# A hybrid decoder block on 8 cores: first weight chunks behind the token tiles, a first unit in halves, transposes ahead of the gate products, and earlier read-backs

## The chip, the cores and the metric

The kernel runs on 8 cores of one Trainium2 chip. Each core works on one of the 8 sequences with its own copy of the weights; nothing is exchanged between cores. The metric is device time in microseconds (us) of the slowest core. TensorE is called PE, VectorE DVE, ScalarE ACT, GpSimd POOL and SyncE SP.

## The reference, cut to what matters

```python
def mixer(xn, ...):
    b_gate, c_gate, h_a, glu_val, glu_gate = split(xn @ w_in)
    y_a = b_gate * causal_depthwise_conv(c_gate * h_a, conv_a_w)      # 3 taps
    g = glu_val * sigmoid(glu_gate)
    z = causal_depthwise_conv(g, conv_b_w) + conv_b_bias              # 31 taps
    y_b = silu(layer_norm(z, ln_b_gain, ln_b_bias))
    return concat(y_a, y_b) @ w_out

h = concat(meta_tokens, x)                     # 16 + 2048 tokens of 1024
h = h + rms_norm(mixer(rms_norm(h, g0)), g1)
h = h + rms_norm(swiglu(rms_norm(h, g2)), g3)  # inner width 2816
return h[:, 16:, :]
```

## The kernel before, in words

The 2048 tokens are 16 tiles of 128 (numbered 1 to 16, x tile 0 being the meta tokens) and 4 groups of 512. The channels of the gated convolution (512) are 4 blocks of 128. A **unit** m is block m % 4 of token group m // 4; 16 units make up the GLU stage.

**How a tile of x gets to PE.** SP loads the tile (`load_x`, line 327; its index i is the tile's number less one, so tiles 5 to 8 are i = 4 to 7). ACT squares and sums it (`x_sq`, 650) and takes ln and exp of the sum (`x_rs`, 656 and 659; from the second group on, once for four tiles). DVE multiplies by the scale and the gain (`x_norm`, 841), PE transposes it (`x_tr`, 407), DVE copies it from PSUM into `xnT` (`x_copy`, 851). The table `X_AT` (213) says in which unit each of these steps of the groups 1, 2 and 3 stands: squares in X_AT and X_AT + 1, `x_norm` in X_AT + 1, transposes and copies in X_AT + 2 and X_AT + 3 (all four in X_AT + 2 for the second group).

**A unit.** PE makes the value product (`glu_v`) and the gate product (`glu_g`), 8 matmuls of 512 columns each (line 400 in `proj`); in the first four units the 16 meta tokens too (448). ACT takes the sigmoid of the gate (673), DVE multiplies into `gt` (868). The weights are 8 chunks in the space of `w_out` (tile `sb_w_out`), each a DMA from POOL's queue (`load_bchunk`, 231) that casts f32 to bf16: 512 KB are read, 256 KB written. Chunks 2c and 2c + 1 are block c's.

**The 31 taps** run on PE, three units behind (`AHEAD`, `conv`, 465: 32 matmuls), from four shifted copies of the product. SP writes `gt` to a scratch tensor `gd` in HBM (`write_g`, 347) and reads three of the copies back (`read_g`, 358), POOL makes the fourth (`copy_g`, 278). SP's queue is in order: in unit m `write_g(m)`, then `read_g(m - 1)`, then, up to m = 7, `load_x(8 + m)`, the load of tile 9 + m.

**Behind the GLU stage** the same 16 block and group pairs run through the 3-tap branch (24 matmuls each, lines 400, 962 and 965), in which DVE and ACT also work off 16 pieces of the layer norm (951, 954 and 737). `ln_pieces(m)` (216) spreads the pieces over the steps m = 4 to 15. Then come the output projection (578), its norm (779, 782, 1025) and the feed-forward part, in two halves of 1024 tokens (lines 400 and 622).

**The start.** A matmul with a row of ones spreads the first norm's gain over the partitions (414), and ACT copies it out of PSUM (637). POOL issues chunk 0 first of all, chunk 1 once tile 2 has landed (`d_x[1]`) and the rest once tile 3 has (`d_x[2]`). SP issues tiles 1 to 4, then two small parameter loads, then, once tile 2 has landed, tiles 5 to 8.

Of the kernel before, what the change touches and what calls it, by code (L numbers as in the profile page):

```python
# [9 lines left out]
AF = mybir.ActivationFunctionType  # L10
# [25 lines left out]
def build_nc():  # L36
# [31 lines left out]
    def sem(name):  # L68
        return root.enter_context(nc.semaphore(name))
# [8 lines left out]
    gain_a = sb(root, "gain_a", [128, D], F32)  # L78
# [3 lines left out]
    banks = [root.enter_context(nc.psum_tensor("bank%d" % i, [128, 512], F32)) for i in range(8)]  # L82
# [79 lines left out]
    s_mix, s_tr2 = sem("s_mix"), sem("s_tr2")  # L162
    s_ba, s_bu, s_down = sem("s_ba"), sem("s_bu"), sem("s_down")

    s_gain, s_xsq, s_xln, s_xrs = sem("s_gain"), sem("s_xsq"), sem("s_xln"), sem("s_xrs")
    s_sig, s_sigm, s_zb, s_sq = sem("s_sig"), sem("s_sigm"), sem("s_zb"), sem("s_sq")
    s_mean, s_msq, s_lstd = sem("s_mean"), sem("s_msq"), sem("s_lstd")
    s_cact, s_tap, s_yb = sem("s_cact"), sem("s_tap"), sem("s_yb")
    s_psq, s_pstd, s_fsq, s_fstd, s_silu = sem("s_psq"), sem("s_pstd"), sem("s_fsq"), sem("s_fstd"), sem("s_silu")

    s_onesr = sem("s_onesr")
    s_xn, s_xT = sem("s_xn"), sem("s_xT")
    s_glu, s_glum, s_zs, s_zz = sem("s_glu"), sem("s_glum"), sem("s_zs"), sem("s_zz")
    s_var, s_rstd, s_ca, s_cah, s_ya = sem("s_var"), sem("s_rstd"), sem("s_ca"), sem("s_cah"), sem("s_ya")
# [38 lines left out]

    def ln_pieces(m):

        return range(max(0, (m - 4) * 16 // 12), max(0, (m - 3) * 16 // 12))

    def chunk_landed(eng, n):
        eng.wait_ge(d_w[n % NWR], 16 * (n // NWR + 1))
# [2 lines left out]
    def pool_prog(pool):  # L222
# [7 lines left out]
        def load_bchunk(j):  # L230
            pool.dma_start(out=w_out[:, j, :], in_=w_in_d[12 + j // 2 + 4 * (j % 2)]).then_inc(d_wb[j], 16)

        pool.memset(ones_row, 1.0).then_inc(s_row, 1)
        load_bchunk(0)
        pool.memset(ident_b[:, :], 1.0).then_inc(s_ident, 1)
        pool.wait_ge(s_ident, 1)
        pool.affine_select(out=ident_b[:, :], in_=ident_b[:, :], pattern=[[-1, 128]], compare_op=ALU.is_equal,
# [2 lines left out]
        for i in range(NRG):  # L240
            pool.memset(gt[i][:, 0:30], 0.0).then_inc(s_zero, 1)

        pool.wait_ge(d_x[1], 16)
        load_bchunk(1)
        pool.wait_ge(d_x[2], 16)
        for j in range(2, 8):
            load_bchunk(j)


# [73 lines left out]
    def sp_prog(sp):  # L323
        def load_x(i):
            if i >= NXS:
                sp.wait_ge(s_xn, i - NXS + 2)
            sp.dma_start(out=ystage[:, i % NXS, :], in_=x_d[i * 128:(i + 1) * 128, :]).then_inc(d_x[i % NXS], 16)

        sp.dma_start(out=grow, in_=gains_d[0:1, :]).then_inc(d_ga, 16)
        sp.dma_start(out=meta_sb, in_=meta_d).then_inc(d_meta, 16)  # L330
        for i in range(4):
            load_x(i)
        sp.dma_start(out=cw[:, :], in_=cw_d).then_inc(d_cw, 16)
        sp.dma_start(out=parT[:, :, :].rearrange("p c k -> p (c k)"), in_=par_d).then_inc(d_par, 16)
        sp.wait_ge(d_x[1], 16)
        for i in range(4, 8):
            load_x(i)


        def write_g(m):  # L340
            cc, tg = m % 4, m // 4
            sp.wait_ge(s_glu, m + 1)
            if tg == 0:
                sp.wait_ge(s_glum, cc + 1)
                sp.wait_ge(s_zero, NRG)
            c0 = 0 if tg == 0 else GOFF
# [13 lines left out]

        for m in range(NU):
            write_g(m)
            if m >= 1:
                read_g(m - 1)

            if m < 8:
                load_x(8 + m)
        read_g(NU - 1)
        sp.wait_ge(s_xn, NT + 1)
        sp.dma_start(out=gain_a[:, :], in_=gains_d[2:3, :].partition_broadcast(128)).then_inc(d_ga, 16)  # L370
        sp.dma_start(out=gain_b[:, :], in_=gains_d[1:2, :].partition_broadcast(128)).then_inc(d_gb, 16)
        sp.wait_ge(s_post, 2 * NT)
        sp.dma_start(out=gain_b[:, :], in_=gains_d[3:4, :].partition_broadcast(128)).then_inc(d_gb, 16)

        def xn2_tr(i):
            sp.wait_ge(s_fn, i + 1)
            sp.dma_start_transpose(out=xn2T[:, :, (i - 8) * 128:(i - 7) * 128], in_=xn[i % 2][:, :]).then_inc(
                d_tr[i % 2], 16)

        sp.wait_ge(s_bu, 2 * NF)  # L380
        xn2_tr(8)
        xn2_tr(9)
        for i in range(NT):
            if 10 + i < NT:
                xn2_tr(10 + i)
            if i < NT - 1:
                sp.wait_ge(s_res, 2 * i + 2)
                sp.dma_start(out=out_d[i * 128:(i + 1) * 128, :], in_=h[:, i, :]).then_inc(d_out, 16)
            else:
                for dh in range(2):  # L390
                    sp.wait_ge(s_res, 2 * i + dh + 1)
                    sp.dma_start(out=out_d[i * 128:(i + 1) * 128, dh * 512:(dh + 1) * 512],
                                 in_=h[:, i, dh * 512:(dh + 1) * 512]).then_inc(d_out, 16)
        sp.wait_ge(d_out, 16 * (NT + 1))


    def pe_prog(pe):
# [20 lines left out]
        def x_tr(n):  # L418
            pe.wait_ge(s_xn, n + 1)
            if n >= 2:  # L420
                pe.wait_ge(s_xT, n - 1)
            if n == 0:
                transpose_tile(banks[4], xn_meta, NMETA, s_xtr)
            else:
                transpose_tile(banks[4 + n % 2], xn_x[(n - 1) % 4], 128, s_xtr)

        pe.wait_ge(s_ident, 2)
        for n in range(5):
            x_tr(n)


        def glu_v(m):
            if m >= 2:
                pe.wait_ge(s_glu, m - 1)
            else:
                pe.wait_ge(s_gain, 2)
            proj(banks[m % 2], wb[2 * (m % 4)], xnT, NMETA + m // 4 * 512, 512, s_bv)

        def glu_g(m):
            if m >= 2:  # L440
                pe.wait_ge(s_sig, m - 1)
            proj(banks[2 + m % 2], wb[2 * (m % 4) + 1], xnT, NMETA + m // 4 * 512, 512, s_bg)

        def glu_meta(cc, gate, done):
            if cc >= 2:
                pe.wait_ge(s_glum, cc - 1)
            for k in range(KD):
                mm = pe.matmul(bank_meta(cc, gate), wb[2 * cc + gate][:, k, :], xnT[:, k, 0:NMETA], start=(k == 0),
                               stop=(k == KD - 1))
            mm.then_inc(done, 1)  # L450
# [15 lines left out]
                                   g4[m % NRG][:, q, 4 * k:4 * k + 512], start=(k == 0), stop=(k == NM - 1))  # L466
            mm.then_inc(s_bz, 1)

        for m in range(NU):
            cc, tg = m % 4, m // 4  # L470
            if cc == 0:
                pe.wait_ge(s_xT, 4 * tg + 5)
            if tg == 0:
                pe.wait_ge(d_wb[2 * cc], 16)
                glu_meta(cc, 0, s_bvm)
            glu_v(m)
            if tg == 0:
                pe.wait_ge(d_wb[2 * cc + 1], 16)
                glu_meta(cc, 1, s_bgm)
            glu_g(m)  # L480
            for t in range(1, NG):
                if m == X_AT[t] + 2:
                    x_tr(4 * t + 1)
                    x_tr(4 * t + 2)
                if m == X_AT[t] + 3 and t >= 2:
                    x_tr(4 * t + 3)
                    x_tr(4 * t + 4)
            if m >= AHEAD:
                conv(m - AHEAD)
            if m == X_AT[1] + 2:  # L490
                x_tr(7)
                x_tr(8)


        def ch(cc, t):
# [131 lines left out]
    def act_prog(act):  # L627
        def norm_stats(n, src, junk, np_, ss, std, done_sq, done_std):
# [1 line left out]
            act.wait_ge(done_sq, n + 1)  # L630
            act.activation(out=scol(std, np_), in_=scol(ss, np_), func=AF.Sqrt, scale=1.0 / D,
                           bias=EPS_RMS).then_inc(done_std, 1)


        for dh in range(2):
            act.wait_ge(s_gbc, dh + 1)
            act.activation(out=gain_a[:, dh * 512:(dh + 1) * 512], in_=banks[dh][:, :], func=AF.Copy).then_inc(s_gain, 1)


        def x_sq(n):  # L640
# [177 lines left out]
    def dve_prog(dve):  # L818
# [293 lines left out]
```

## Time and profile before

| | |
|---|---|
| median of 3 runs (slowest core) | 739.82 us (736.58 to 740.58) |
| the profiled execution | 736.3 us, span of its slowest core 734.8 us (core 6) |
| spans of the other cores | 729.8 to 733.8 us |
| busy share of core 6 | PE 96%, DVE 40%, ACT 32%, POOL 21% |
| from the start to the feed-forward part | 0 to 273 us, then 462 us |

Times in the trace count from the start of the span. What lies around it is 736.3 - 734.8 = 1.5 us.

### The profile page before, as it was taken

Reading aid. Unit: us, or ns where it says so; the run is one execution under the profiler, and the core shown is the slowest. Engines: PE = TensorE matmul, PEld = TensorE weight load, DVE = VectorE, ACT = ScalarE, POOL = GpSimd, SP = SyncE. Lnnn points to the kernel's source line nnn. Section 1 sums busy time; section 2 is a strip of 40 time slices with the busy share of each in tenths; the row PEclk is TensorE's granted clock in tenths of the full one; section 3 lists DMA queues with packets and bytes.
Section 4 is the critical chain, followed back from the end, with each engine's and each line's share of the span. In section 5 each row is a group of like instructions: output and inputs, shape, how many; then the busy total and the mean of one; then the engine's idle time right before and its main releaser. Section 6 shows DMA issues by size and latency. Waiting matters only on the chain.

```text
span 734.8 us, 11367 instructions; the slowest of 8 cores (729.8 to 734.8 us)
## 1 busy us (share of the span) xinstructions
PE 708.1 (96%) x3860; PEld 324.8 (44%) x3860; DVE 293.4 (40%) x487; ACT 235.2 (32%) x483; POOL 151.1 (21%) x247
## 2 busy tenths in 40 slices
PE   3989999999999999999999999999999999999996
PEld 2434444444444544444444444444444444444442
DVE  4257553489886872211211254432221221113332
ACT  5545633565446652111111143212111111112111
POOL 3666573001003322222221100000111111000000
PEclk9999999999999999999999999999999999999999
DMA  8965776145226999777764542213544544301111
GB/s 199 201 174 150 167 145 152 36 88 102 44 43 118 203 155 209 121 113 115 116 102 71 86 103 80 80 58 83 86 71 73 86 71 74 58 1 58 58 58 58
DMA packets 44826, 74.68 MB, mean 102 GB/s; under 512 B 12625, under 2 KB 20945, under 8 KB 44770
## 3 DMA queue, kind: packets, MB, share of 16 engines
q0 software_dynamic: 21600, 44.57, 37.3%
q1 hardware_dynamic: 23170, 29.38, 13.9%
q8 instruction: 32, 0.52, 0.3%
q14 instruction: 24, 0.20, 0.1%
HBM read 97.48 MB, written 10.53 MB: 147 GB/s over the span
## 4 chain that ended last, share of the span: by engine, by line
PE 88%; DVE 3%; issue 3%; ACT 2%; DMA 2%; SPq 0%; DVEq 0%; ACTq 0%
PE bank L400 58%; PE bank L622 21%; PE bank L578 6%; PE bank L465 2%; DMA sb_y<-x 1%; PE bank L407 1%; DVE sb_xnT L851 1%; ACT sb_zb L650 1%; DMA sb_g4mem<-gd 1%; DVE sb_zb L841 1%; DVE sb_gt L868 0%; ACT L656 0%; DVE sb_sq L951 0%; ACT sb_tmpA L673 0%; DVE sb_h L1025 0%
## 5 line engine op out<-in xcount | busy, mean ns | idle before, releaser
L400 PE MATMUL bank<-sb_xn2T,sb_wr 128*128 128x512 bf16 x1408 | 304.2, 379 | 0.0
L400 PEld LDWEIGHTS bank<-sb_xn2T,sb_wr 128*128 128x128 bf16 x1408 | 137.6, 98 | 166.3
L1054 DVE TENSOR_TENSOR sb_actb<-bank,sb_sring 128x512 bf16<-128x512 f32 x88 | 60.8, 691 | 238.2 <-PE bank L400 236.8
L622 PE MATMUL bank<-sb_w_down,sb_actb 128*128 128x512 bf16 x704 | 152.3, 379 | 0.0
L808 ACT ACTIVATE sb_sring<-bank 128x512 f32<-128x512 f32 x88 | 52.5, 597 | 243.2 <-PE bank L400 243.1
L622 PEld LDWEIGHTS bank<-sb_w_down,sb_actb 128*128 128x128 bf16 x704 | 68.8, 98 | 83.2
L400 PE MATMUL bank<-sb_xnT,sb_wr 128*128 128x512 bf16 (+1 forms) x448 | 85.9, 350 | 0.0
L227 POOL DMA_DIRECT2D sb_wr<-w_gate x44 | 23.2, 528 | 273.3 <-PE bank L400 273.3
L400 PE MATMUL bank<-sb_xnT,sb_w_out 128*128 128x512 bf16 x256 | 62.6, 398 | 3.2 <-DVE sb_xnT L851 3.2
L400 PEld LDWEIGHTS bank<-sb_xnT,sb_wr 128*128 128x128 bf16 x448 | 38.6, 97 | 46.5 <-issue 3.1
L278 POOL COPY sb_g4mem<-sb_gt 32x540 bf16<-32x540 bf16 x64 | 52.6, 822 | 29.2 <-PE bank L465 10.7
L578 PE MATMUL bank<-sb_w_out,sb_y 128*128 128x512 bf16 x256 | 56.9, 379 | 1.4 <-DVE sb_h L1025 1.4
L779 ACT ACTIVATE sb_sq_junk<-bank 128x512 bf16<-128x512 f32 x32 | 19.1, 596 | 108.4 <-PE bank L622 108.4
L400 PEld LDWEIGHTS bank<-sb_xnT,sb_w_out 128*128 128x128 bf16 x256 | 24.4, 101 | 36.3 <-issue 12.7
L578 PEld LDWEIGHTS bank<-sb_w_out,sb_y 128*128 128x128 bf16 x256 | 24.6, 98 | 29.9 <-issue 1.8
L227 POOL DMA_DIRECT2D sb_wr<-w_up x44 | 23.2, 528 | 65.9 <-PE bank L400 64.2
L997 DVE TENSOR_TENSOR sb_t_tok<-bank,sb_gain_b 128x512 f32<-128x512 f32 x32 | 22.0, 687 | 28.7 <-ACT sb_sq_junk L779 28.7
L465 PE MATMUL bank<-sb_g4mem,sb_w 128*32 128x512 bf16 x512 | 30.6, 380 | 1.5 <-DMA sb_g4mem<-gd 1.5
L1004 DVE TENSOR_TENSOR sb_stats<-sb_stats 128x1 f32<-128x1 f32 x16 | 2.5, 158 | 60.9 <-ACT sb_sq_junk L779 60.9
L1013 DVE SCALAR_TENSOR_TENSOR sb_h<-sb_t_tok,sb_stats,sb_h 128x512 f32<-128x512 f32 x32 | 22.6, 748 | 3.1 <-DVE sb_stats L1008 3.1
L308 POOL DMA_DIRECT2D sb_h<-x x16 | 13.9, 870 | 45.9 <-DVE sb_h L1025 45.9
L1025 DVE SCALAR_TENSOR_TENSOR sb_h<-bank,sb_stats,sb_gain_b 128x512 f32<-128x512 f32 x32 | 22.5, 746 | 1.7
(95 smaller groups left out, 458.8 us busy)
## 6 DMA issues: line engine op xcount, KB each, us to landing
sb_wr<-w_gate POOLq DMA_DIRECT2D x44, 256.0 KB, 3.5
sb_wr<-w_up POOLq DMA_DIRECT2D x44, 256.0 KB, 4.5
sb_y<-x SPq DMA_DIRECT2D x16, 512.0 KB, 6.9
sb_h<-x POOLq DMA_DIRECT2D x16, 512.0 KB, 7.9
out<-sb_h SPq DMA_DIRECT2D x15, 512.0 KB, 2.6
sb_g4mem<-gd SPq DMA_DIRECT2D x48, 135.0 KB, 3.9
sb_w_down<-w_down POOLq DMA_DIRECT2D x22, 256.0 KB, 6.6
sb_wr<-w_in POOLq DMA_DIRECT2D x12, 256.0 KB, 4.6
```

The lines of the kernel that those rows point to most:

```text
L227: pool.dma_start(out=wring[n % NWR][:, :, :].rearrange("p k e -> p (k e)"), in_=chunks[n][0]).then_inc(d_w[n % NWR], 16)
L278: pool.tensor_copy(g4[m % NRG][96:128, q, :], gt[m % NRG][32 * q:32 * q + 32, 18:18 + G4W]).then_inc(s_gc, 1)
L400: mm = pe.matmul(bank[:, 0:ncol], w[:, k, :], src[:, k, col0:col0 + ncol], start=(k == 0), stop=(k == KD - 1))
L465: mm = pe.matmul(banks[6 + m % 2][32 * q:32 * q + 32, :], w4[:, 4 * cc + q, k, :], g4[m % NRG][:, q, 4 * k:4 * k + 512], start=(k == 0), s ...
L578: mm = pe.matmul(banks[2 * (i % 3) + dh][:, :], y[:, k, i * 128:(i + 1) * 128], w_out[:, k, dh * 512:(dh + 1) * 512], start=(k == 0), stop ...
L622: mm = pe.matmul(banks[bank_d(g) + dh][:, :], actb[:, f, j * 128:(j + 1) * 128], w_down[:, f, dh * 512:(dh + 1) * 512], start=(f == 0), st ...
L779: act.activation(out=dst[:, dh * 512:(dh + 1) * 512], in_=banks[bank0 + dh][:, :], func=AF.Square, accum_out=scol(SH + 2 * i + dh)).then_i ...
L808: act.activation(out=sring[n % 2][:, :], in_=bank_a(n)[:, :], func=AF.Silu).then_inc(s_silu, 1)
L997: dve.tensor_tensor(out=t1_tok[:, cols], in0=banks[bank0 + dh][:, :], in1=gain_b[:, cols], op=ALU.mult).then_inc(s_post, 1)
L1013: dve.scalar_tensor_tensor(out=h[:, i, cols], in0=t1_tok[:, cols], scalar=scol(G_RS + i), in1=h[:, i, cols], op0=ALU.mult, op1=ALU.add).th ...
L1025: dve.scalar_tensor_tensor(out=dst[:, dh * 512:(dh + 1) * 512], in0=banks[bank0 + dh][:, :], scalar=scol(RS + i), in1=gain_b[:, dh * 512:( ...
L1054: dve.tensor_tensor(out=actb[:, f, t2 * 512:(t2 + 1) * 512], in0=bank_u(n)[:, :], in1=sring[n % 2][:, :], op=ALU.mult).then_inc(s_act, 1)
```

## The change

1. **Chunks.** Chunk 0 no longer goes out first: POOL issues it once tile 3 has landed, and chunks 1 to 7 once tile 4 has. SP issues tiles 5 to 8 once chunk 3 has landed (`d_wb[3]`), no longer once tile 2 has.
2. **The gain's copy** out of PSUM is made by DVE, no longer by ACT.
3. **The first unit** is written out: value product over tokens 1 to 256, transposes of tile 4, gate product over the same tokens, then both over tokens 257 to 512. It begins when tiles 1 and 2 are in `xnT` and chunk 0 has landed.
4. **Transposes.** From unit 1 on, a unit's transposes stand between its value and its gate product instead of behind the gate product; in unit 3, tiles 7 and 8 stand behind the gate product and ahead of `conv(0)` instead of behind it. DVE's copies of them move from behind the unit's `glu` to ahead of it (tiles 7 and 8 stay behind it).
5. **Read-backs.** From unit 8 on, `read_g(m)` follows its own `write_g(m)`; in unit 8 `read_g(7)` and `read_g(8)` both do.
6. **Layer-norm pieces.** `ln_pieces` spreads the 16 pieces over the steps 4 to 14 instead of 4 to 15.

```diff
     def ln_pieces(m):
-        return range(max(0, (m - 4) * 16 // 12), max(0, (m - 3) * 16 // 12))
+        return range(min(16, max(0, (m - 4) * 16 // 11)), min(16, max(0, (m - 3) * 16 // 11)))
@@ pool
         pool.memset(ones_row, 1.0).then_inc(s_row, 1)
-        load_bchunk(0)
...
-        pool.wait_ge(d_x[1], 16)
-        load_bchunk(1)
         pool.wait_ge(d_x[2], 16)
-        for j in range(2, 8):
+        load_bchunk(0)
+        pool.wait_ge(d_x[3], 16)
+        for j in range(1, 8):
             load_bchunk(j)
@@ sp
-        sp.wait_ge(d_x[1], 16)
+        sp.wait_ge(d_wb[3], 16)
         for i in range(4, 8):
             load_x(i)
...
         for m in range(NU):
             write_g(m)
-            if m >= 1:
+            if 1 <= m <= 8:
                 read_g(m - 1)
+            if m >= 8:
+                read_g(m)
             if m < 8:
                 load_x(8 + m)
-        read_g(NU - 1)
@@ pe
-        for n in range(5):
+        for n in range(4):
             x_tr(n)
...
+        pe.wait_ge(s_gain, 2)
+        pe.wait_ge(s_xT, 3)
+        pe.wait_ge(d_wb[0], 16)
+        glu_meta(0, 0, s_bvm)
+        first_half(0, 0, None)
+        x_tr(4)
+        pe.wait_ge(d_wb[1], 16)
+        glu_meta(0, 1, s_bgm)
+        first_half(1, 0, None)
+        pe.wait_ge(s_xT, 5)
+        first_half(0, 256, s_bv)
+        first_half(1, 256, s_bg)
+
+        for m in range(1, NU):
...
             glu_v(m)
+            for t in range(2, NG):
+                if m == X_AT[t] + 2:
+                    x_tr(4 * t + 1)
+                    x_tr(4 * t + 2)
+                if m == X_AT[t] + 3:
+                    x_tr(4 * t + 3)
+                    x_tr(4 * t + 4)
             if tg == 0:
                 pe.wait_ge(d_wb[2 * cc + 1], 16)
                 glu_meta(cc, 1, s_bgm)
+            if m == X_AT[1] + 2:
+                x_tr(5)
+                x_tr(6)
             glu_g(m)
-            for t in range(1, NG):
...
-            if m >= AHEAD:
-                conv(m - AHEAD)
             if m == X_AT[1] + 2:
                 x_tr(7)
                 x_tr(8)
+            if m >= AHEAD:
+                conv(m - AHEAD)
@@ act
-        for dh in range(2):
-            act.wait_ge(s_gbc, dh + 1)
-            act.activation(out=gain_a[:, dh * 512:(dh + 1) * 512], in_=banks[dh][:, :], func=AF.Copy).then_inc(s_gain, 1)
@@ dve
+        for dh in range(2):
+            dve.wait_ge(s_gbc, dh + 1)
+            dve.tensor_copy(gain_a[:, dh * 512:(dh + 1) * 512], banks[dh][:, :]).then_inc(s_gain, 1)
...
+                if m == X_AT[t] + 2:
+                    x_copy(4 * t + 1)
+                    x_copy(4 * t + 2)
+                if m == X_AT[t] + 3 and t >= 2:
+                    x_copy(4 * t + 3)
+                    x_copy(4 * t + 4)
             if m < 4:
                 glu_meta(m)
             glu(m)
...
-                if m == X_AT[t] + 2:
-                    x_copy(4 * t + 1)
-                    x_copy(4 * t + 2)
-                if m == (X_AT[t] + 2 if t == 1 else X_AT[t] + 3):
-                    x_copy(4 * t + 3)
-                    x_copy(4 * t + 4)
+            if m == X_AT[1] + 2:
+                x_copy(7)
+                x_copy(8)
```

## Rows read from the trace of the kernel before

**Rows 1.** Spans and granted TensorE clock of the cores, 1.000 being full speed.

```profile
core 3: 733.8 us, clock 0.997
...
core 6: 734.8 us, clock 0.996
```

**Rows 2.** Window of core 6: us, busy us (instructions) per engine, PE clock, DMA share, GB/s.

```profile
273.00:425.00 152.00, 152.00 (x706) 68.85 (x705) 31.46 (x47) 29.32 (x50) 32.38 (x60) 1.00 0.70 115
```

**Rows 3.** PE's timeline, core 6: start, us, line, tiles, count, idle before and releaser.

```profile
21.04 0.36 PE L448 MATMUL bank<-sb_xnT,sb_w_out 128*128 128x16 bf16 x8 [1.05 <-DVE sb_xnT L851]
21.25 3.57 PE L400 MATMUL bank<-sb_xnT,sb_w_out 128*128 128x512 bf16 x8
...
29.40 1.89 PE L400 MATMUL bank<-sb_xnT,sb_w_out 128*128 128x512 bf16 x8
...
40.58 1.91 PE L465 MATMUL bank<-sb_g4mem,sb_w 128*32 128x512 bf16 x32 [0.37 <-DMA sb_g4mem<-gd]
44.26 1.21 PE L407 MATMUL bank<-sb_ident_b,sb_zb 128*128 128x128 bf16 x16 [1.77 <-DVE sb_xnT L851]
46.52 5.30 PE L400 MATMUL bank<-sb_xnT,sb_w_out 128*128 128x512 bf16 x16 [1.05 <-DVE sb_xnT L851]
...
72.76 3.61 PE L400 MATMUL bank<-sb_xnT,sb_w_out 128*128 128x512 bf16 x16 [1.05 <-DVE sb_xnT L851]
...
126.28 1.91 PE L465 MATMUL bank<-sb_g4mem,sb_w 128*32 128x512 bf16 x32 [1.17 <-DMA sb_g4mem<-gd]
```

**Rows 4.** POOL's timeline at the start, core 6: issue of chunks 1, and 2 to 7.

```profile
12.42 0.58 POOL L231 DMA_DIRECT2D sb_w_out<-w_in  x1 [9.11 <-DMA sb_y<-x]
13.65 3.17 POOL L231 DMA_DIRECT2D sb_w_out<-w_in  x6 [0.65 <-DMA sb_y<-x]
```

**Rows 5.** DMA queue of POOL, window 6 to 8: packets, MB, share of 16 engines.

```profile
q0 software_dynamic: 97, 0.19, 87.2%
```

**Rows 6.** Both DMA queues in the window from 18 to 20 us (q1 is SP's).

```profile
q1 hardware_dynamic: 90, 0.32, 53.4%
q0 software_dynamic: 86, 0.16, 50.8%
```

**Rows 7.** The queue of SP from 10 to 12, and of POOL from 28 to 30.

```profile
q1 hardware_dynamic: 166, 0.62, 86.6%
```

```profile
q0 software_dynamic: 176, 0.32, 104.8%
```

**Rows 8.** DMAs under way at 13.3 to 13.5 (tile 8), and the page's part 6: us to landing.

```profile
sb_y<-x SPq DMA_DIRECT2D x1, 512.0 KB, 13.4
```

```profile
sb_wr<-w_gate POOLq DMA_DIRECT2D x44, 256.0 KB, 3.5
```

**Rows 9.** ACT's timeline, core 6: the square of tile 8.

```profile
33.11 1.06 ACT L650 ACTIVATE sb_zb<-sb_y 128x1024 bf16<-128x1024 f32 x1
```

**Rows 10.** DVE's timeline, core 6: norms of tiles 5 and 6, copies 7 and 8, norms 9 and 10.

```profile
36.30 3.04 DVE L841 SCALAR_TENSOR_TENSOR sb_xn<-sb_y,sb_stats,sb_gain_a 128x1024 bf16<-128x1024 f32 x2 [3.46 <-ACT sb_stats L659]
...
44.98 1.29 DVE L851 COPY sb_xnT<-bank 128x1024 bf16<-128x1024 bf16 x2 [0.26 <-PE bank L407]
...
59.36 2.48 DVE L841 SCALAR_TENSOR_TENSOR sb_xn<-sb_y,sb_stats,sb_gain_a 128x1024 bf16<-128x1024 f32 x2 [3.07 <-ACT sb_stats L659]
```

**Rows 11.** SP's timeline (issue of tile 16's load) and ACT's (its square), core 6.

```profile
73.31 0.38 SPq L327 DMA_DIRECT2D sb_y<-x  x1
```

```profile
80.90 1.06 ACT L650 ACTIVATE sb_zb<-sb_y 128x1024 bf16<-128x1024 f32 x1 [0.27 <-DMA sb_y<-x]
```

**Rows 12.** What core 3's and core 6's PE waited for between 110 and 226: total, times, longest.

```profile
PE bank L578 <- DVE sb_h L1025: 1.4, 1, 1.4
PE bank L465 <- DMA sb_g4mem<-gd: 1.2, 1, 1.2
```

**Rows 13.** ACT's timeline, core 6: last layer-norm piece, first square of the output projection.

```profile
218.54 0.81 ACT L737 ACTIVATE sb_y<-sb_sq,sb_parT 128x512 bf16<-128x512 f32 x1 [0.58 <-DVE sb_sq L954]
219.50 0.60 ACT L779 ACTIVATE sb_h<-bank 128x512 f32<-128x512 f32 x1
```

More of the change, by code:

```diff
@@ L163, in build_nc @@
     s_ba, s_bu, s_down = sem("s_ba"), sem("s_bu"), sem("s_down")
-    s_gain, s_xsq, s_xln, s_xrs = sem("s_gain"), sem("s_xsq"), sem("s_xln"), sem("s_xrs")
+    s_xsq, s_xln, s_xrs = sem("s_xsq"), sem("s_xln"), sem("s_xrs")
     s_sig, s_sigm, s_zb, s_sq = sem("s_sig"), sem("s_sigm"), sem("s_zb"), sem("s_sq")
@@ L169, in build_nc @@
     s_psq, s_pstd, s_fsq, s_fstd, s_silu = sem("s_psq"), sem("s_pstd"), sem("s_fsq"), sem("s_fstd"), sem("s_silu")
-    s_onesr = sem("s_onesr")
+    s_onesr, s_gain = sem("s_onesr"), sem("s_gain")
     s_xn, s_xT = sem("s_xn"), sem("s_xT")
@@ L467, in conv, with first_half @@
             mm.then_inc(s_bz, 1)
-        for m in range(NU):
+        def first_half(gate, col0, done):
+            for k in range(KD):
+                mm = pe.matmul(banks[2 * gate][:, col0:col0 + 256], wb[gate][:, k, :],
+                               xnT[:, k, NMETA + col0:NMETA + col0 + 256], start=(k == 0), stop=(k == KD - 1))
+            if done is not None:
+                mm.then_inc(done, 1)
+        pe.wait_ge(s_gain, 2)
[11 more added lines that the diff above has]
+        for m in range(1, NU):
             cc, tg = m % 4, m // 4
@@ L479, in pe_prog @@
                 glu_meta(cc, 1, s_bgm)
+            if m == X_AT[1] + 2:
+                x_tr(5)
+                x_tr(6)
             glu_g(m)
-            for t in range(1, NG):
-                if m == X_AT[t] + 2:
[L483 to L487, printed above, removed]
-            if m >= AHEAD:
-                conv(m - AHEAD)
             if m == X_AT[1] + 2:
@@ L906, in dve_prog @@
                     x_norm(4 * t + 4)
-                if m == X_AT[t] + 2:
-                    x_copy(4 * t + 1)
-                    x_copy(4 * t + 2)
-                if m == (X_AT[t] + 2 if t == 1 else X_AT[t] + 3):
-                    x_copy(4 * t + 3)
-                    x_copy(4 * t + 4)
+            if m == X_AT[1] + 2:
+                x_copy(7)
+                x_copy(8)
             if m >= AHEAD:
```

## The prediction

> **What bounds the kernel now.** I read the spans of the cores first, then windows by stage, then PE's timeline in each stage with idle time, then what ended each idle stretch. The slowest core is 6, and core 3 stands 1.0 us below it [rows 1]: what a change is worth on core 6 alone counts at most that much. From 273 us on PE never stops [rows 2]; the later windows are like it, and nothing of the change reaches there. All that can move lies before. There PE is idle in few places: until its first product at 21.04; before `conv(0)`, behind unit 3 (0.37), before tile 7's transpose (1.77) and before unit 4 (1.05); before unit 8 (1.05) and, with the same row, unit 12; before `conv(14)` (1.17) [rows 3]; before the fourth tile of the output projection (1.4, on both cores) [rows 12]. Two stretches also run slowly: unit 0's value product takes 3.57 us, against 1.89 later, and unit 4's two products 5.30 against 3.61 [rows 3]. The reader should see that all stops up to unit 12 but the first `conv` end at a DVE copy into `xnT`: the way of x's tiles, not the weights, sets each group's start.
>
> **The start (changes 1 to 3).** Chunk 0 took 87.2% of the engines for 2 us, with some at either side: 2.0 to 2.5 us of DMA time [rows 5]. Without it the tiles land about 2.0 us earlier (bounds 0 and 2.5; 2.0, as the first tile's own way into the chip doesn't shorten). Tile 3 landed when POOL went on at 13.65 [rows 4], so now at 11.65, and chunk 0 is issued at 11.95. How long that takes is not shown for such a spot: 3.5 us for a lone chunk [rows 8] gives 15.4; chunk 1, issued at 12.42 [rows 4] and moving from about 17, gives about 18.0. I take the middle, 16.7. Tiles 1 and 2 are in `xnT` by about 15.5, so the chunk ends this wait. Unit 0 then begins at 16.7 instead of 21.04, 4.3 us earlier.
>
> Is this kept? Chunks alone move 0.32 MB in 2 us [rows 7], 1.6 us for one of 0.26 MB, so chunk 3 lands at 16.7 + 3 x 1.6 = 21.5. Only then do tiles 5 to 8 go out; before the change they went out at about 12. They start moving some 2 us later, at 23.5, when chunk 4 is in (23.1) and 2.75 chunks are left. Side by side the queues move 0.32 and 0.16 MB in 2 us [rows 6], 3.3 us for a tile and 3.3 for a chunk: chunks end at 32.6 with 2.75 tiles in, and the last 1.25 tiles go alone at 0.62 MB in 2 us [rows 7], 1.7 us each: tile 8 lands at 34.7 (bounds 33.4 and 36.0 by chunk 0's two ends). Before, it was issued at 13.3 and landed 13.4 us later, at 26.7 [rows 8], long before ACT squared it at 33.11 [rows 9]. From that square to tile 5's norm on DVE at 36.30 [rows 10] are 3.2 us, so that norm now starts at 34.8 + 3.2 = 38.0, 1.7 late. The 4.3 us gained in front turn into a wait between units 3 and 4.
>
> From tile 5's norm to unit 4 DVE is busy all but 0.26 us [rows 10]: four norms, two products, four copies; the change only reorders them. Norms 5 and 6 took 3.04 us beside POOL's shifted copy, norms 9 and 10 took 2.48 without [rows 10]. POOL's copy for unit 1 will be over by 38, so I take 0.5 off (0 to 0.56). The Trainium skill, SBUF — State Buffer, section Who interferes with whom, says that such an instruction, with two SBUF inputs, fully blocks against a POOL instruction that reads SBUF. By that rule the gain is what is left of one POOL copy at each of two collisions, of the same size as the rows' difference. `conv(0)` (1.91) [rows 3] used to fill a gap, and now stands behind tile 8's transpose and beside the last copies: it ends 0.3 us after them. Unit 4 starts 1.7 - 0.5 + 0.3 = **1.5 us later** (bounds -0.1 and +2.8).
>
> **Units 6 to 12 (change 4).** Ahead of units 8 and 12 DVE is busy without a gap from the first norm (59.36 [rows 10] and, for unit 12, in the same pattern) to the last copy. Copies ahead of `glu(7)` save its 0.6 us there, but tile 10's transpose now stands ahead of the gate product of unit 6 and waits for its norm (1.2 us of idle PE that was covered), as tiles 11 and 12 do in unit 7 for the copies. Adding up in order, unit 8 starts at 72.85 instead of 72.76: **+0.1**. The stop of 1.05 [rows 3] isn't removed, it is moved. But `glu(7)` ends 1.5 us later, and on SP `write_g(7)`, `read_g(6)` and the load of tile 16 stand behind it. That load went out at 73.31, and ACT already waited 0.27 us for it at 80.90 [rows 11]. At 74.8 it lands about 1.5 us later, and with it tile 13's norm and unit 12 shift. The reordering alone would put unit 12 0.1 off; with the load it is **+1.3** (bounds 0 and 1.5). Where the queues are emptier by then it would cost nothing.
>
> **Behind unit 12 (changes 5 and 6).** `read_g(14)` goes out some 5 us earlier, so the wait of 1.17 before `conv(14)` [rows 3] goes on core 6, and core 3 has none [rows 12]: **-1.2 or 0**. SP's wait for the write's landing holds up nothing, since the next thing is `write_g` of a later unit. The layer norm ends a step earlier: ACT's last piece ran to 219.35 and pushed the first square to 219.50 [rows 13]; now ACT is free when the last product of the 3-tap branch is there, about 217.1. DVE's load stays (steps with two pieces take 5.6 us, with one 4.4, against PE's 5.2, and they now alternate, mean 5.0). The wait of 1.4 [rows 12] is gone: **-1.4**; next late is PE itself.
>
> **Sum.** Core 6: 1.5 + 0.1 + 1.3 - 1.2 - 1.4 = +0.3, 735.1; core 3: 1.5 + 0.1 + 1.3 - 1.4 = +1.5, 735.3, now the slowest. That is 0.5 us over 734.8; with the 1.5 around it 736.8 against the profiled 736.3. That execution lies 3.5 us below the median of 739.8, near the lowest of the runs, so I add the 0.5 to the median: **740.3 us, no change**.
>
> **Rivals.** (a) *The 4.3 us are kept*: tiles 5 to 8 get through beside the chunks much faster than rows 6 say, tile 8 landing by 29.5. For it: ACT is done with its earlier squares by then. Against: 6.3 MB must be read behind 14 us, at the roughly 0.32 MB/us that rows 6 and 7 give when a chunk's 0.52 MB read are counted. Unit 4 would start 4.3 + 0.5 - 0.3 = 4.5 us earlier, core 3 end at 733.8 - 4.5 + 0.1 + 1.3 - 1.4 = 729.3: 735.3.
> (b) *A part of it*: tile 8 lands at 33.0 and tile 16's load is in time. Core 3: 0 + 0.1 + 0 - 1.4: 738.5.
> (c) *Slower*: PE is idle from about 34 us to tile 5's norm at 38 and again between transposes, far more than before. Before, its clock fell to half at unit 4 after 2.8 us of stops, and cost 5.30 - 3.61 = 1.7 us on the slow cores [rows 3]. If it is at half speed for `conv(0)` too (1.9 us more) and tile 8 lands at 36.0 (1.3 more), core 3 is at +4.7: 744.5. It decides once PE's wait between units 3 and 4 is longer than `conv(0)`'s cover. The Trainium skill, TensorE: Matmul & The Clock Gate, section HAM oscillation, describes work split by DMA waits, where each burst starts at half clock again; by it this case is likelier than the rows say, which show the fall on some cores only.
> (d) *Chunk 0 out of the way brings nothing* to tiles 1 to 4, bound by their own start. All is 2 us later: 742.3.
>
> **How the numbers follow.** Forecast 0.53 (its own range 737.5 to 743), (a) 0.19, (b) 0.10, (c) 0.12, (d) 0.06. About 0.5%, 3.7 us, is what a measurement of this kernel can tell from no change: faster holds (a) and tails of (b) and the forecast, 0.26; slower (c) and tails, 0.18; within 0.56. Range 735.0 to 744.0: it cuts half of (a) and a part of (c).
>
> **What would show it.** Unit 0 starting near 16.7; SP's loads of tiles 5 to 8 at about 21.5; ACT waiting for tiles 5 to 8; unit 4 no earlier than 46.5; unit 8 and 12 starting without idle before them but with idle before transposes 10 to 16; no wait before `conv(14)` nor in the output projection. It is wrong if ACT's square of tile 8 begins before 33 us, if the first norm of tiles 13 to 16 is not late, or if the clock falls elsewhere.

## The result, and the profile after

The changed kernel is slower by half a per cent: median 741.4 us against 737.9 us for the kernel before (20 runs of each), ratio **1.0049, 95% interval 1.0038 to 1.0061**. The profiled execution's slowest core takes 738.6 us against 734.8, 3.8 us more where the sum had said 0.5. In some executions, whatever the kernel, the cores of a die run slower at a lower granted clock; the ratios, and the means over several executions below, leave these out.

Spans and granted clock of the cores after, answering to [rows 1]:

```profile
core 0: 738.6 us, clock 0.991
...
core 3: 737.5 us, clock 0.992
core 4: 733.2 us, clock 0.991
core 5: 737.2 us, clock 0.991
core 6: 736.3 us, clock 0.989
```

Core 6, on which the prediction was worked out, is 1.5 us longer than before; core 0, only the fifth longest before at 732.5, is 6.1 us longer and now the slowest. So the first thing to look at is all eight cores. From PE's and DVE's timelines of each core I took five starts. The table has their means over the 8 cores, for the two kernels and for the experiments below:

| kernel | first unit | tile 5's norm | conv(1) | conv(8) | output projection | ratio (95%) |
|---|---|---|---|---|---|---|
| before | 20.2 | 35.1 | 50.1 | 92.9 | 210.2 | 1 |
| after | 16.1 | 39.5 | 53.4 | 98.3 | 215.5 | 1.0049 (1.0038-1.0061) |
| a1_order | 19.7 | 39.8 | 55.5 | 98.7 | 216.0 | 1.0055 (1.0034-1.0077) |
| a2_reads | 20.3 | 35.5 | 50.3 | 93.5 | 212.0 | 1.0004 (0.9982-1.0025) |
| a3_pieces | 20.6 | 35.3 | 50.4 | 93.6 | 211.2 | 0.9970 (0.9952-0.9988) |
| a4_transposes | 20.9 | 35.8 | 49.6 | 95.9 | 212.4 | 1.0016 (1.0000-1.0033) |
| c1_transposes_tile16_early | 20.3 | 35.5 | 49.2 | 94.0 | 210.4 | 0.9989 (0.9975-1.0002) |
| b1_after_old_dma_order | 18.1 | 35.3 | 49.2 | 94.5 | 212.2 | 1.0011 (0.9988-1.0034) |
| b2_after_old_reads | 15.8 | 39.0 | 53.0 | 98.6 | 215.3 | 1.0058 (1.0039-1.0077) |
| b3_after_tiles_earlier | 17.0 | 37.1 | 51.4 | 97.5 | 215.3 | 1.0048 (1.0029-1.0067) |
| c2_after_fill | 15.6 | 38.8 | 52.4 | 97.9 | 216.1 | 1.0068 (1.0042-1.0094) |
| d1_pieces_tile16_early | 20.4 | 35.2 | 49.8 | 92.5 | 210.2 | 0.9964 (0.9951-0.9977) |
| d2_after_best | 16.6 | 33.7 | 47.6 | 92.0 | 208.6 | 0.9961 (0.9943-0.9979) |
| d3_transposes_pieces_tile16 | 20.4 | 35.2 | 49.0 | 93.4 | 209.9 | 0.9961 (0.9947-0.9975) |

How fine these means are can be read off entries that should agree: before, a2_reads, a3_pieces and d1_pieces_tile16_early run the same code up to unit 6, and their `conv(1)` lies between 49.8 and 50.4 us; before and a3_pieces do up to `conv(8)` too, and differ by 0.7 there. A single core is much coarser: core 3's `conv(1)` began at 51.98 before and at 47.43 in a3.

The row "after" against "before" says where the time went: 4.1 us gained at the first unit, 4.4 lost at tile 5's norm, 3.4 at `conv(1)`, 5.4 at `conv(8)`, 5.4 still at the output projection, and 4.0 at the end (mean of the eight spans), since 1.4 came back there.

PE's timeline of core 6 after, answering to [rows 3]:

```profile
14.76 0.40 PE L449 MATMUL bank<-sb_xnT,sb_w_out 128*128 128x16 bf16 x8
...
32.72 0.36 PE L449 MATMUL bank<-sb_xnT,sb_w_out 128*128 128x16 bf16 x8 [4.27 <-DVE sb_gt L899]
33.72 3.57 PE L401 MATMUL bank<-sb_xnT,sb_w_out 128*128 128x512 bf16 x8 [0.64 <-DVE sb_gt L893]
...
39.21 0.61 PE L408 MATMUL bank<-sb_ident_b,sb_xn 128*128 128x128 bf16 x8 [1.72 <-DVE sb_xn L866]
40.79 0.83 PE L408 MATMUL bank<-sb_ident_b,sb_xn 128*128 128x128 bf16 x8 [0.97 <-DVE sb_xn L866]
...
44.73 1.20 PE L408 MATMUL bank<-sb_ident_b,sb_zb 128*128 128x128 bf16 x16
45.92 1.91 PE L466 MATMUL bank<-sb_g4mem,sb_w 128*32 128x512 bf16 x32
48.08 3.40 PE L401 MATMUL bank<-sb_xnT,sb_w_out 128*128 128x512 bf16 x15 [0.25 <-issue]
```

The first unit starts 6.3 us earlier. But unit 2's products are through by 28.5, and unit 3 then waits 4.27 us, for unit 1's product on DVE. ACT's timeline shows why, first core 6, then core 0:

```profile
29.74 1.06 ACT L671 ACTIVATE sb_zb<-sb_y 128x1024 bf16<-128x1024 f32 x1 [8.31 <-DMA sb_y<-x]
...
32.13 0.59 ACT L694 ACTIVATE sb_tmpA<-bank 128x512 f32<-128x512 f32 x1
...
34.21 1.06 ACT L671 ACTIVATE sb_zb<-sb_y 128x1024 bf16<-128x1024 f32 x1 [0.43 <-DMA sb_y<-x]
```

```profile
34.59 1.06 ACT L671 ACTIVATE sb_zb<-sb_y 128x1024 bf16<-128x1024 f32 x1 [7.02 <-DMA sb_y<-x]
```

ACT stands 8.31 us in front of tile 5's square, and unit 1's sigmoid (L694), whose gate product was through at 24.6, is queued behind that square and the next; behind that stand DVE's product and PE's banks. On the eight cores this wait is 6.8 to 9.8 us. The issues on core 6, POOL's and SP's, answering to [rows 4]:

```profile
10.50 0.70 POOL L231 DMA_DIRECT2D sb_w_out<-w_in  x1 [8.29 <-DMA sb_y<-x]
12.02 3.70 POOL L231 DMA_DIRECT2D sb_w_out<-w_in  x7 [0.82 <-DMA sb_y<-x]
```

```profile
21.45 2.17 SPq L326 DMA_DIRECT2D sb_y<-x  x4
```

On core 0 chunk 0 goes out at 13.64 and the tiles at 24.55. What the queues moved on core 6, windows 24 to 26 and 28 to 30, answering to [rows 6, 7]:

```profile
q0 software_dynamic: 168, 0.31, 97.4%
q1 hardware_dynamic: 8, 0.03, 7.2%
```

```profile
q1 hardware_dynamic: 192, 0.70, 99.7%
q0 software_dynamic: 3, 0.00, 0.6%
```

Tile 5 was issued at 21.45, and until 26 SP's queue moved next to nothing: the chunks had the engines to themselves, and only then came the tiles, at 0.70 MB in 2 us.

DVE's timeline of core 6, answering to [rows 10], and PE's waits of core 6 from 110 to 226 us, answering to [rows 12]:

```profile
37.40 3.13 DVE L866 SCALAR_TENSOR_TENSOR sb_xn<-sb_y,sb_stats,sb_gain_a 128x1024 bf16<-128x1024 f32 x2 [3.83 <-ACT sb_stats L680]
```

```profile
PE bank L466 <- POOL sb_g4mem L277: 1.8, 1, 1.8
PE bank L466 <- DMA sb_g4mem<-gd: 0.8, 1, 0.8
```

The wait of 1.4 before the output projection's fourth tile is gone, on every core. New waits stand ahead of `conv(12)` and `conv(13)`.

One thing in PE's rows became faster. Unit 4's two products take 3.40 us in the kernel after on core 6, against 5.30 before [rows 3], and the granted clock over them is 1.00 against 0.68. Core 3's PE before has the same slow row, and its row after (49.72, 3.61 us) stands under experiment 7:

```profile
46.75 5.30 PE L400 MATMUL bank<-sb_xnT,sb_w_out 128*128 128x512 bf16 x16 [1.05 <-DVE sb_xnT L851]
```

From unit 4's start to `conv(1)` the eight cores take 4.7 us before and 3.5 after in the mean. It is 3.3 to 3.6 on every core of every kernel here that has change 4, a4_transposes among them, and 4.2 to 5.3 in the mean of each kernel without it. With change 4 `conv(0)` runs right in front of unit 4; without it the stops of 1.77 and 1.05 us [rows 3] stand there.

### The profile page after: what moved, and what is told of

The parts are those of the page before. It is cut to its first block, busy times and chain, and to the rows that moved or that the text cites. A ratio compares the mean times of both kernels' runs of the same rounds, so it can differ in the third digit from the quotient of the medians.

```text
span 738.6 us, 11326 instructions; the slowest of 8 cores (733.2 to 738.6 us)
## 1 busy us (share of the span) xinstructions
PE 706.1 (96%) x3802; PEld 327.9 (44%) x3876; DVE 292.4 (40%) x489; ACT 234.3 (32%) x481; POOL 147.3 (20%) x247
## 4 chain that ended last, share of the span: by engine, by line
PE 85%; DMA 7%; issue 2%; ACT 2%; DVE 2%; SPq 1%; POOL 1%; DVEq 0%; ACTq 0%; POOLq 0%
PE bank L401 54%; PE bank L648 20%; PE bank L604 7%; DMA sb_y<-x 4%; PE bank L466 2%; DMA gd<-sb_gt 1%; DMA sb_w_out<-w_in 1%; PE bank L408 1%; ACT sb_zb L671 1%; SPq L357 1%; DVE sb_xn L866 1%; POOL sb_g4mem L277 1%; ACT L677 1%; DVE sb_xnT L876 0%; DVE sb_gt L893 0%
## 5 line engine op out<-in xcount | busy, mean ns | idle before, releaser
L401 PE MATMUL bank<-sb_xnT,sb_w_out 128*128 128x512 bf16 x225 | 55.8, 390 | 2.3 <-issue 1.1
L277 POOL COPY sb_g4mem<-sb_gt 32x540 bf16<-32x540 bf16 x64 | 49.2, 769 | 26.5 <-DVE sb_gt L893 14.8
L401 PEld LDWEIGHTS bank<-sb_xnT,sb_w_out 128*128 128x128 bf16 x240 | 22.4, 100 | 30.0 <-issue 7.7
```

The lines of the kernel that those rows point to most:

```text
L277: pool.tensor_copy(g4[m % NRG][96:128, q, :], gt[m % NRG][32 * q:32 * q + 32, 18:18 + G4W]).then_inc(s_gc, 1)
L401: mm = pe.matmul(bank[:, 0:ncol], w[:, k, :], src[:, k, col0:col0 + ncol], start=(k == 0), stop=(k == KD - 1))
```

## The experiments

Ratios are to the kernel before, run in the same five rounds. "Before" and "after" name the base of an edit; the numbers of the changes are those of the diff's list.

**1. The order of the transfers alone** (change 1 on the kernel before).

```diff
-        load_bchunk(0)
...
-        pool.wait_ge(d_x[1], 16)
-        load_bchunk(1)
         pool.wait_ge(d_x[2], 16)
-        for j in range(2, 8):
+        load_bchunk(0)
+        pool.wait_ge(d_x[3], 16)
+        for j in range(1, 8):
@@ sp
-        sp.wait_ge(d_x[1], 16)
+        sp.wait_ge(d_wb[3], 16)
```

> The kernel before with change 1 alone: chunk 0 behind tile 3, chunks 1 to 7 behind tile 4, tiles 5 to 8 behind chunk 3. Theory L (late tiles cost the time): ACT waits 5 us or more for tile 5, tile 5's norm on DVE starts 1 to 7 us later than in the kernel before on every core, and the time rises by 3 to 5 us (ratio 1.004 to 1.007). Rival T (the order of the transposes costs it): the wait between units is absorbed, ratio 0.998 to 1.002.

Measured 1.0055 (743.4 us): the whole loss. ACT waits 2.8 to 6.9 us for tile 5, whose norm is 4.7 us late in the mean. The undivided first unit hardly starts sooner (19.7 against 20.2), so the earlier tiles are not even used.

**2. The old order of transfers in the kernel after** (change 1 undone in it, nothing else).

```diff
@@ pool: the lines above, back
@@ sp
-        sp.wait_ge(d_wb[3], 16)
+        sp.wait_ge(d_x[1], 16)
```

> The changed kernel with change 1 alone undone: chunk 0 first, chunk 1 behind tile 2, the others behind tile 3, tiles 5 to 8 behind tile 2. Theory L: ACT no longer waits for tile 5, tile 5's norm starts before 37 us on all cores, and the 0.55% that change 1 cost alone come back: ratio to the kernel before 0.999 to 1.000. Rival (the parts' losses overlap, since a core that waits for tiles hides the rest): 1.002 to 1.004.

Measured 1.0011 (739.2): within its interval the loss is gone. Tile 5's norm is back at 35.3 in the mean, though not before 37 on every core (39.21 on core 3). From both sides, change 1 carries the loss.

**3. Tiles 5 to 8 behind tile 4 instead of behind chunk 3** (in the kernel after). The rival to "the tiles come too late" is that the chunks would have come too late otherwise.

```diff
-        sp.wait_ge(d_wb[3], 16)
+        sp.wait_ge(d_x[3], 16)
```

> The changed kernel with one wait changed: SP issues tiles 5 to 8 once tile 4 has landed, no longer once chunk 3 has. The chunks keep their new places. Theory L (the wait for chunk 3 is the cause): tile 5 lands by 22 us, tile 5's norm starts at 35 to 37, ratio to before 0.999 to 1.001. Rival (it is the chunks that come late, whatever the tiles do): chunks 2 to 7 now share with the tiles, PE waits for chunks in units 1 to 3, ratio 1.003 to 1.005.

Measured 1.0048: as slow as the kernel after. ACT no longer waits for tile 5. In its place, PE waits for chunk 1, 2.6 to 5.4 us on the eight cores. Core 0's timeline has:

```profile
24.45 0.36 PE L449 MATMUL bank<-sb_xnT,sb_w_out 128*128 128x16 bf16 x8 [3.55 <-DMA sb_w_out<-w_in]
```

`conv(1)` is 2.0 us earlier than in the kernel after, and still 1.3 later than before. The 2.0 are lost again behind it: on cores 0 to 3 ACT waits 2.3 to 3.2 us for tile 16 (experiment 6), and `conv(7)` comes 11.1 to 11.5 us behind `conv(6)`. So the wait of SP is not the fault by itself. Once the chunks stand behind tiles 3 and 4, either they or tiles 5 to 8 come too late. The order before had chunk 0 out of the way first of all.

**4. Read-backs alone, and undone** (change 5 on the kernel before; change 5 taken out of the kernel after).

```diff
-            if m >= 1:
+            if 1 <= m <= 8:
                 read_g(m - 1)
+            if m >= 8:
+                read_g(m)
...
-        read_g(NU - 1)
```

> The kernel before with change 5 alone: from unit 8 on each read-back right behind its own write. Theory S (SP's queue becomes a chain: landing of the write, about 5 us, then 1.25 us of issuing, more than PE's 5.4 us for a unit): writes of units 12 to 15 go out up to 6 us behind their product, PE waits before convolutions 12 to 14, and the time rises by 1 to 3 us (1.001 to 1.004). My prediction's reason: the wait of 1.2 us before convolution 14 goes and nothing takes its place, time falls by 0 to 1.2 us (0.998 to 1.000).

> The changed kernel with change 5 alone undone, each read-back behind the next unit's write again. Theory S (in the changed kernel SP's chain of a write's landing and a read's issue makes PE wait at convolutions 12 to 14): those waits go and the time is 1 to 2 us lower than the changed kernel's, ratio to before 1.002 to 1.0035. Rival (the chain is hidden, as change 5 alone measured 1.0004): 1.0045 to 1.005.

Measured 1.0004 alone, and 1.0058 against the kernel after's 1.0049 when undone: nothing that the ratios resolve, both times. SP's timeline of the kernel after, core 6, shows that locally it is worse than nothing:

```profile
106.67 0.37 SPq L346 DMA_DIRECT2D gd<-sb_gt  x1
111.57 1.25 SPq L357 DMA_DIRECT2D sb_g4mem<-gd  x3
112.93 0.37 SPq L346 DMA_DIRECT2D gd<-sb_gt  x1
117.65 1.25 SPq L357 DMA_DIRECT2D sb_g4mem<-gd  x3
```

The product of unit 12 is ready at 102.3 and its write goes out at 106.67, since SP was waiting for the previous write to land. Its read-back goes out at 111.57. In the kernel before the same write went out right behind its product, and the read-back at 108.83. What was meant to come earlier comes 2.7 us later. It costs little because the copies are needed three units on: the waits ahead of the convolutions are 0.8 and 1.8 us on core 6, in a2_reads 1.9 on core 0, 3.5 on core 4 and none on four cores. The profiled executions lean to a loss: from `conv(8)` to the output projection a2_reads takes 118.5 us in the mean against 117.3 before, and the kernel after 117.2 against 116.7 with the change undone.

**5. Layer-norm pieces alone** (change 6 on the kernel before).

```diff
-        return range(max(0, (m - 4) * 16 // 12), max(0, (m - 3) * 16 // 12))
+        return range(min(16, max(0, (m - 4) * 16 // 11)), min(16, max(0, (m - 3) * 16 // 11)))
```

> The kernel before with change 6 alone: the 16 layer-norm pieces over 11 steps. Expected by all theories: PE's wait of 1.4 us in the output projection goes, the time falls by 1.4 us (0.998). Rival: DVE falls behind in the steps with two pieces and PE waits for it there, no change.

Measured 0.9970 (736.8), 2.2 us. From the start of the output projection to the end of the span the eight cores gain 1.5 us in the mean against before, the wait of 1.4 and a little. ACT's timeline of core 6, answering to [rows 13]:

```profile
214.27 0.81 ACT L737 ACTIVATE sb_y<-sb_sq,sb_parT 128x512 bf16<-128x512 f32 x1 [0.58 <-DVE sb_sq L954]
216.81 0.60 ACT L779 ACTIVATE sb_h<-bank 128x512 f32<-128x512 f32 x1 [1.73 <-DVE sb_y L982]
```

The last piece ends 1.7 us before the first square, which it used to push back. Over the timed executions the mean of the eight spans is 1.5 us lower (732.8 against 734.3), as the forecast of 1.4 had it.

**6. The transposes alone** (change 4 on the kernel before), **and with the load of tile 16 taken ahead of unit 7's write**.

```diff
             glu_v(m)
+            for t in range(2, NG):
+                if m == X_AT[t] + 2:
+                    x_tr(4 * t + 1)
+                    x_tr(4 * t + 2)
...
             glu_g(m)
```

```diff
@@ sp, in c1_transposes_tile16_early
         for m in range(NU):
+            if m == 7:
+                load_x(15)
             write_g(m)
...
-            if m < 8:
+            if m < 7:
                 load_x(8 + m)
```

> The kernel before with change 4 alone: transposes ahead of the gate products, copies ahead of the products on DVE. Theory L: units 4 and 8 start within 0.3 us of where they did, tile 16's load goes out 1.5 us later and unit 12 starts 1 to 1.5 us later, the time rises by 1 to 1.5 us (1.0015 to 1.002). Rival T: the stalls at the transposes and the clock cost most of the change's loss, 3 us or more (1.004).

> The kernel before with change 4, and the load of tile 16 ahead of unit 7's write and read-back on SP. Change 4 alone measured 1.0016. Theory T16 (its loss is the later load of tile 16): ACT doesn't wait for tile 16, unit 12 starts where it did, ratio 0.9995 to 1.0005. Rival (the stalls at the transposes are the loss): 1.001 to 1.002.

Measured 1.0016 and 0.9989, each within about 0.15%: the one load, issued 2.8 us earlier in the mean (at 70.1 against 72.9), is worth 0.27%, 2.0 us. Without its delay the transposes cost nothing; what little they gain is told under experiment 8. In a4_transposes, SP, ACT and PE of core 3:

```profile
70.97 0.38 SPq L327 DMA_DIRECT2D sb_y<-x  x1
```

```profile
80.90 1.06 ACT L653 ACTIVATE sb_zb<-sb_y 128x1024 bf16<-128x1024 f32 x1 [3.92 <-DMA sb_y<-x]
```

```profile
85.63 0.61 PE L407 MATMUL bank<-sb_ident_b,sb_xn 128*128 128x128 bf16 x8 [2.97 <-DVE sb_xn L844]
```

On cores 0, 3, 6 and 7 `conv(7)` comes 10.5 to 11.6 us behind `conv(6)`, on the others 7.3 to 7.8. With the load early, ACT squares tile 16 on core 3 without a wait for it, in c1_transposes_tile16_early:

```profile
76.79 1.06 ACT L655 ACTIVATE sb_zb<-sb_y 128x1024 bf16<-128x1024 f32 x1
```

**7. Is it the clock?** In the kernel after PE's granted clock is 0.72 on core 6 between 28 and 46 us. Here 24 matmuls whose results nobody reads are put into unit 3 of the kernel after, 16 ahead of its value product and 8 ahead of tile 5's transpose.

```diff
+            if m == 3:
+                for r in range(2):
+                    for k in range(KD):
+                        pe.matmul(banks[5][:, :], wb[0][:, k, :], xnT[:, k, NMETA:NMETA + 512],
+                                  start=(k == 0), stop=(k == KD - 1))
```

> The changed kernel with 24 more matmuls in unit 3 whose results nobody reads: 16 ahead of the unit (3.5 us at full clock), where PE waits 3 to 5 us for unit 1's product, and 8 ahead of tile 5's transpose, where it waits again. Nothing else is changed. Theory C (part of the loss is the clock: in the changed kernel unit 3's products run at half clock, 3.3 to 3.6 us instead of 1.9, and its gate product ends late): with the clock up, the gate product takes 1.9 us, unit 4 starts 1 to 1.5 us earlier, ratio to before 1.003. Rival W (only the late tiles count; DVE's chain sets unit 4 and a slow PE is hidden): no change, 1.0045 to 1.005.

Measured 1.0068 against 1.0049; the intervals overlap, and nothing is gained. Core 3's PE, first in the kernel after, then in c2_after_fill:

```profile
35.96 3.56 PE L401 MATMUL bank<-sb_xnT,sb_w_out 128*128 128x512 bf16 x8 [0.64 <-DVE sb_gt L893]
...
43.34 3.31 PE L401 MATMUL bank<-sb_xnT,sb_w_out 128*128 128x512 bf16 x8
...
49.72 3.61 PE L401 MATMUL bank<-sb_xnT,sb_w_out 128*128 128x512 bf16 x16
```

```profile
34.88 1.89 PE L401 MATMUL bank<-sb_xnT,sb_w_out 128*128 128x512 bf16 x8 [0.66 <-DVE sb_gt L902]
...
42.70 1.89 PE L401 MATMUL bank<-sb_xnT,sb_w_out 128*128 128x512 bf16 x8
46.19 1.21 PE L408 MATMUL bank<-sb_ident_b,sb_zb 128*128 128x128 bf16 x16 [1.61 <-DVE sb_xnT L885]
...
49.23 3.63 PE L401 MATMUL bank<-sb_xnT,sb_w_out 128*128 128x512 bf16 x16
```

The fill held the clock: both products take 1.89 us. Unit 4 starts half a microsecond earlier, with its tile 5 norm 0.4 us earlier too, and the time saved stands as a wait of 1.61 us for DVE. The slow clock in unit 3 lay beside DVE's norms and copies. This says nothing of the slow clock at unit 4 in the kernels without change 4, which was changed only together with the order of the transposes.

**8. A version that beats both.** Three ways to put together what paid: pieces and the early load of tile 16 on the kernel before; the same with change 4; and the kernel after with changes 1 and 5 undone and the early load.

```diff
@@ d1 = before + change 6 + load_x(15) ahead of write_g(7)
@@ d3 = d1 + change 4
@@ d2 = after - change 1 - change 5 + load_x(15) ahead of write_g(7)
```

> The kernel before with change 6 and the load of tile 16 ahead of unit 7's write and read-back. Change 6 alone measured 0.997. If ACT's wait for tile 16 in the kernel before (0.3 to 1.4 us on four cores) costs time, 0.996; if it is hidden, 0.997.

> The kernel before with changes 4 and 6 and the early load of tile 16: the parts that measured 0.9989 and 0.997. If they add, 0.996, and this is the fastest; if change 4 is worth nothing once tile 16 is in time, the same as the run with changes 6 and tile 16 alone.

> The changed kernel with changes 1 and 5 undone and the load of tile 16 ahead of unit 7's write: what is left are the halves of unit 0, the gain's copy on DVE, the transposes' places and the pieces. With change 1 undone alone 1.0011 was measured, with the early tile 16 the transposes alone 0.9989 instead of 1.0016. Theory T16: 0.997 to 0.9985. Rival (halves and gain copy cost something themselves): over 1.000.

Measured 0.9964, 0.9961 and 0.9961: all three beat both kernels, about 3 us under before, and the ratios can't tell them apart. d2_after_best had been expected at 0.997 to 0.9985 and came out better. d1_pieces_tile16_early does it with a handful of lines. In its profiled execution d2_after_best is 2.2 us ahead of d1_pieces_tile16_early at `conv(1)` and 1.7 at the output projection, but the timed runs are equal.

The spans of all eight cores, which every timed execution has, say more. Their mean over the executions is 733.2 us before, 731.0 in d1_pieces_tile16_early, 730.5 in d3_transposes_pieces_tile16 and 729.9 in d2_after_best, each with a standard error of 0.2 at most. So change 4 does gain, 0.5 us, and d2_after_best's lead is the kernel's, about 1 us. It does not reach the metric, since its cores lie further apart: its slowest core stands 3.4 us above the mean of the eight, in the other two 2.3, and ends at 733.3 in both d1_pieces_tile16_early and d2_after_best. Why they lie further apart was not tried.

## Why the prediction was right or wrong

It forecast 740.3 us and no change. The kernel after took 741.4, but with 737.9 for the kernel before beside it the change is 3.5 us, at the edge of what the forecast's 0.5% called none, and not the 0.5 us of its sum. That the time itself was only 1.1 us off is luck: the median that it started from, of three runs, was 1.9 us too high, and the change 3.0 too small.

- **The start.** "Unit 0 then begins at 16.7 instead of 21.04": 14.76 on core 6, a mean of 16.1 against 20.2. The gain of 4.3 was met in the mean (4.1). Tile 3 had landed at 10.50, not 11.65, and chunk 0 came in under 4.3 us. That was core 6: in the mean POOL is released by tile 3 at 11.8, against 13.0 before, 1.2 us earlier where the working had 2.0.
- **Not kept.** "The 4.3 us gained in front turn into a wait between units 3 and 4": the gain was lost as said, but the wait stands ahead of unit 3. The step left out what is queued behind ACT's waiting square, a sigmoid and through it PE's banks. It does not change the end, since tile 5's norm waits for the squares in any case.
- **The landing.** SP's issue at 21.5 was met on core 6 (21.45; 21.2 to 24.6 on all), and tile 8 at 34.7 nearly so: its square began at 34.21 behind a wait. The working was wrong in both halves: the queues did not share the engines, the tiles began 4 us behind their issue, and then ran at 0.70 MB in 2 us instead of 0.62. The errors cancelled.
- **The failed step: "Unit 4 starts 1.5 us later".** On core 6, where it was worked out, it was met: 48.08 against 46.52. It was then taken over for core 3 and for the kernel, and there it failed: core 3 starts unit 4 3.0 us later (49.72 against 46.75), core 0 8.2, and the mean of the eight 4.5 (49.9 against 45.4). The mechanism held. What failed is the base. I worked from core 6, whose norm of tile 5 at 36.30 [rows 10] was late before (mean 35.1), and whose chunk 0 goes out among the first after (10.50, the cores lying between 10.47 and 13.64). Against the mean, my own 38.0 would have been 2.9 late; that other cores' chunks land later adds 1.5: 4.4. "Core 6, then core 3" was the draw of one execution: in 26 executions of the kernel before each of the eight cores is the slowest 2 to 5 times, and their mean spans lie between 732.7 and 733.9 us.
- **Left out: the clock at unit 4.** The sum has no term for the 1.9 us that unit 4's products lose before on core 6 and no longer lose after. With it `conv(1)` comes 0.3 us earlier on core 6 (51.41 against 51.75), and the 4.5 of the mean become 3.4, still 1.9 more than the term. The two misses work against each other. By its own signs the working was wrong here: the clock did "fall elsewhere", in unit 3, and on core 6 the first norm of tiles 13 to 16 is not late (83.56 against 84.09), though in the mean it is, by 4.3.
- **Norms less contention, "0.5 off".** On core 6 they took 3.13 us, not 2.48 [rows 10]: POOL was busy for 4.56 of the 7 us from 34 to 41. POOL's copies had moved along with the late unit. The Trainium skill, SBUF — State Buffer, section Who interferes with whom, says that a DVE instruction with two SBUF inputs contends with a POOL instruction that reads SBUF. The rows agree: 3.13 us beside the copies, 2.48 without.
- **Units 8 and 12, +0.1 and +1.3.** Between `conv(1)` and the output projection the kernel after loses 2.0 us in the mean, against 1.4. The mechanism is right. The pair of experiment 6 prices tile 16's load at 2.0 us (term 1.3, bound 1.5) in another kernel, where core 3 waits 3.92 us for it. Within the kernel after the wait is smaller, 0.5 to 2.1 us on seven cores and none on core 6. The stop of 1.05 ahead of units 8 and 12 is gone, and a shorter one (0.59 on core 6) stands inside the units ahead of a transpose.
- **"SP's wait for the write's landing holds up nothing": false.** It holds up the next unit's write by 4.4 us and makes the read-backs later. The term of -1.2 or 0 came out at 0 in time; on core 6 the waits grew from 1.2 to 2.6 us.
- **Output projection, -1.4.** Met: the wait is gone on every core, and each gains 1.1 to 1.7 us from there to its end.
- **The rivals.** (a) and (b) fall: unit 4 is late, not early. (d) falls with unit 0 at 14.76. (c) said 4.7 us on core 3 from the clock and the late tiles. Its late tiles came true on other cores (core 0 squares tile 8 at 38.68), the price of the clock did not: `conv(0)` ran in 1.91 us, and experiment 7 shows that the slow clock in unit 3 costs nothing. The times of (a) to (c) add core 3's shift to the median, where the forecast adds the shift of the slowest core; reckoned like the forecast, each is 1.0 lower, (c) 743.5. By the Trainium skill, TensorE: Matmul & The Clock Gate, section HAM oscillation, each burst between waits starts at half clock again; the rows of unit 3 agree (3.57 and 3.31 us for a product of 1.89), but they lie in DVE's shadow.

The parts add up, as far as each can be told (0.2% either way). Alone they are +0.55% (change 1), +0.04% (5), -0.30% (6) and +0.16% (4), in sum +0.45% against 0.49% measured. The new first unit was run only together with others: with DVE's copy of the gain it is what d2_after_best has beyond d3_transposes_pieces_tile16, and the mean of the cores is 0.6 us lower there (729.9 against 730.5), the ratio the same. Which of the two gives the 0.6 was not tried.

## What to carry to other kernels

When a change moves transfers at the start of a many-core kernel, work the chain out for the spread of the cores and not for the one that happened to end last in the profile; the cores here differed by 3 us in when their first tiles landed, and the one where they landed last was the slowest after the change. The mean over the cores resolves 0.5 us where the time of the slowest core doesn't, but what counts is the slowest. A gain at the front is kept only if the next thing from memory is as early too: here the DMA engines were busy for 85% or more from 12 us on until the second group's tiles were in (core 6), so every order of chunks and tiles only chose who was late. And before moving an instruction behind a wait on an in-order queue, price what is queued behind it: a load that went out 2.8 us later cost 2.0 us, and read-backs that were put "directly behind their write" went out later than before.

## What the runs showed of the hardware

- Two DMA queues did not share evenly here. With all chunks queued on POOL's, SP's tiles, issued at 21.45, moved 0.03 MB up to 26 us while the chunks moved 0.29 to 0.34 MB in each 2 us; in the kernel before, with the tiles issued ahead of most of the chunks, both moved together from 18 us on (0.32 and 0.16 MB) [rows 6]. There it was the chunks that began late: issued from 12.42 on, they moved nothing up to 16.
- A chunk stream with its cast moved 0.31 MB written in 2 us at 97% of the engines, plain tiles 0.70 MB at 99.7%: a byte in SBUF costs over twice as much by the one as by the other, about what two bytes read for each one written would give.
- PE's clock: with stops of 1.77 and 1.05 us and a transpose between them in front of unit 4, its products ran at a granted clock of 0.68 (core 6, before); with `conv(0)` in front of them at 1.00.
- The first tiles' landing differs between cores by about 3 us in one execution: chunk 0, released by tile 3, went out at 10.47 on core 4 and at 13.64 on core 0.
